# Two expert blocks in one transfer: the PEER tables streamed in 1 MB pieces into three places

## The chip, the core and the metric

The kernel runs on one core of one Trainium2 chip. What counts is device time in microseconds (us) from one launch; the time before is the median of three runs, and lower is better. The core has a matrix engine (TensorE, called PE here), a vector engine (DVE), a scalar engine (ACT), a general engine (POOL) and SyncE (SP), which in this kernel only issues transfers. Sixteen DMA engines move the data of all queues.

## What is computed

One inference step of a two-layer decoder trunk for a prompt of 272 rows (16 meta tokens and 256 tokens) and a sample group of 64 rows, 336 rows in all, width 1024. Layer 0 mixes tokens with a gated recurrence, layer 1 with forgetting attention. After each mixer stands a PEER block, which takes most of the time:

```python
def chunk(xb):
    q = (xb @ w_q).reshape(PEER_CHUNK, PEER_HEADS, D_KEY)
    s1 = jnp.einsum('thc,hkc->thk', q[..., :D_HALF], keys1)
    s2 = jnp.einsum('thc,hkc->thk', q[..., D_HALF:], keys2)
    ...
    sc, j = lax.top_k(cand, PEER_TOPK)
    idx = jnp.take_along_axis(cand_idx, j, axis=-1)
    g = jax.nn.softmax(sc, axis=-1)
    act = jax.nn.gelu(jnp.einsum('thkd,td->thk', u[idx], xb))
    w = (g * act)
    return jnp.einsum('thk,thkd->td', w, v[idx])
```

There are 16384 experts a layer; `u` and `v` hold a row of 1024 float32 for each of them, 64 MB a table and layer. Each row of x picks 16 experts in each of 8 heads, 128 in all.

## The kernel before

The 336 rows lie in three tiles of 128, 128 and 80 rows. The kernel does the PEER block in two ways at once. For tile 0 it gathers the picked rows: POOL issues one indirect transfer of 512 KB for each of the 128 picks (`gather`, L626), first of `u`, then of `v`, into five places (`ROWS`, GRING = 5); DVE takes a dot product with each gathered `u` row (`dot`, L1443) and later adds each weighted `v` row to x (`add_row`, L1451). A place is free when DVE has used it (`rows_used`).

For tiles 1 and 2 (208 rows in layer 0, 192 in layer 1) it computes with all 16384 experts. The tables are streamed in blocks of 128 experts, 512 KB each: 128 blocks of `u`, then 128 of `v`. SP issues them in order (`load_experts`, L497) into a ring of six places (`EXP`, RING = 6). PE's `u_part` (L821) multiplies each `u` block with x, 8 products of 128 columns, and ACT applies gelu into `act` (L1068). Then `scatter` (L834) builds, for four rows of x at a time, the weights of the picked experts from two one-hot tables of POOL (L632) and ACT, and DVE multiplies them into `act` (L1498). Then `v_part` (L847) multiplies each `v` block with `act`, summing over all blocks in the 8 PSUM banks. The result is copied out by ACT and DVE (`y_t`, L989 and L1201), transposed and added to x, with a layer norm.

What sets the order around the change: everything on SP is one queue in program order. For each block SP waits until PE has left the place (`ring_left`: the product's completion in `u_part`, the counter `v_rows_used` in `v_part`), then issues the transfer; PE waits for the place's semaphore `ring_in`. So a block is asked for when PE ends the block six before it. At use 160 of a layer, which is `v` block 32 (NORM_LOAD, `all_experts`), SP first issues two loads of 512 KB, gain and bias of the next layer norm (`load_ln`, L475 and L476), which do not go through the ring. POOL issues the last `u` gathers and the first `v` gathers before it makes the one-hot tables, and DVE does all dots before its share of `scatter`.

Of the kernel before, what the change touches and what calls it, by code (L numbers as in the profile page):

```python
# [12 lines left out]
D = 1024  # L13
# [17 lines left out]
PH, TK, NK = 8, 16, 128  # L31
# [20 lines left out]

N0 = TT
TD = T - N0
RING = 6
USES_A_LAYER = 2 * NK
GRING = 5
GRP = 4
TDS = [sum(RP[layer][1:]) for layer in range(DEPTH)]
# [4 lines left out]
EXP_AFTER = [8, 28, 56]  # L64
SL_AFTER = [64, 100]
GELU_AFTER = 120
NORM_LOAD = 160
EARLY_SUMS = 8


# [128 lines left out]
def trunk(nc, a, o):  # L199
# [4 lines left out]
    def place(name, shape, dt=F32, cell=base):  # L204

        size = 4 * int(np.prod(shape[1:]))
        t = nc.alloc_sbuf_tensor_at(name, shape, dt, offset=cell[0])
        cell[0] += (size + 31) // 32 * 32
        return t
# [3 lines left out]
    XT = place("x_transposed", [128, C, T])  # L213
# [28 lines left out]
    b = [RB0]  # L242
# [9 lines left out]
    c = [RC0]  # L252
# [7 lines left out]


    RING0 = RA0 + 4 * NK * TD
    GRING0 = RING0 + 4 * RING * D
    Z0 = GRING0 + 4 * GRING * D
    ACTS = place("act", [128, NK, TD], cell=[RA0])
    EXP = [place(f"expert_rows{n}", [128, D], cell=[RING0 + 4 * n * D]) for n in range(RING)]
    ROWS = place("gathered_rows", [N0, GRING, D], cell=[GRING0])
    WQ_AT = [[RA0 + 32 * D, RA0 + 48 * D, RING0, GRING0], [RA0 + 16 * D * j for j in range(4)]]
    WQS = [[place(f"peer_w_q{layer}_{j}", [128, C, 512], cell=[WQ_AT[layer][j]]) for j in range(4)] for layer in range(DEPTH)]
# [3 lines left out]
    c = [SCR_AT]  # L273
# [14 lines left out]
    c = [Z0]  # L288
# [16 lines left out]
    b = [RA0]  # L305
# [10 lines left out]
    c = [RC0]  # L316
# [17 lines left out]
    c = [RC0]  # L334
# [33 lines left out]
    ring_in = [sem(f"ring_in{n}") for n in range(RING)]  # L368
# [31 lines left out]
    def ps(name, rows, lo, hi):  # L400
        n = at[name][0]
        return BANK[n][0:rows, lo:hi]
# [20 lines left out]
    def ring_use(layer, use):  # L423
        slot = use % RING
        before = layer * len(range(slot, USES_A_LAYER, RING)) + use // RING
        if use >= RING:
            return slot, before, (layer, use - RING)
        return slot, before, (layer - 1, range(slot, USES_A_LAYER, RING)[-1]) if layer else None

    def ring_left(eng, layer, use):  # L430
        kind, b = divmod(use, NK)
        if kind == 0:
            computed(eng, ("u", layer, b))
        elif b < NK - 1:
            eng.wait_ge(v_rows_used, layer * (NK - 1) + b + 1)
        else:
            computed(eng, ("v", layer, C - 1))

# [8 lines left out]
    def _(sp):  # L447
# [43 lines left out]
        def load_experts(layer, use):  # L491
            slot, before, last = ring_use(layer, use)
            if last:
                ring_left(sp, *last)
            kind, b = divmod(use, NK)
            src = v_dram[layer, b * NK:(b + 1) * NK, :] if kind else u_dram[layer, b]
            sp.dma_start(EXP[slot][:, :], src).then_inc(ring_in[slot], 16)  # L497

        def all_experts(layer, first):
            for use in range(first, USES_A_LAYER):  # L500
                if use == NORM_LOAD:
                    sp.wait_ge(pairs_ready, 2 * NT * (layer + 1))
                    load_ln(2 * layer + 1, a["ln_ffn_g"][layer], a["ln_ffn_b"][layer])
                load_experts(layer, use)
# [16 lines left out]
        sp.dma_start(WFF[:, :, :], wf[:, :, 3 * D:3 * D + H]).then_inc(wff_loaded, 16)  # L521
        sp.dma_start(BF[:, :], a["fox_b_f"].rearrange("l h -> h l")).then_inc(wff_loaded, 16)
        computed(sp, ("q12", 0, 5))
        for use in range(4):
            load_experts(0, use)
        computed(sp, ("s12", 0, 7))
        all_experts(0, 4)

        def load_wf(blk):
            sp.dma_start(WF[:, WF_BLOCKS.index(blk) % 3, :, :], wf[:, :, blk * 512:blk * 512 + 512]).then_inc(wf_loaded[blk], 16)  # L530
# [34 lines left out]
        sp.wait_ge(stored, STORES[0])  # L565
        load_wq(1, range(4))
        load_keys(1)
        for use in range(4):
            load_experts(1, use)
        computed(sp, ("s12", 1, 7))  # L570
        all_experts(1, 4)
        sp.wait_ge(ln_done, NT * 3 + 1)
        store(o["y_sample"].rearrange("b s d -> (b s) d"), X[0:NS, 0, :])
        yp = o["y_prompt"].rearrange("b s d -> (b s) d")
# [138 lines left out]
    def _(pe):  # L713
# [99 lines left out]

        def u_part(layer):
            for b in range(NK):
                slot, before, _ = ring_use(layer, b)
                pe.wait_ge(ring_in[slot], 16 * (before + 1))
                name = ("u", layer, b)
                begin(pe, name)
                for c in range(C):  # L820
                    last = pe.matmul(ps(name, 128, 0, TDS[layer]), lhsT=EXP[slot][:, c * 128:c * 128 + 128], rhs=XT[:, c, N0:N0 + TDS[layer]],  # L821
                                     start=c == 0, stop=c == C - 1)
                done(name, last)
                if b in SL_AFTER:
                    slots_transposed(layer, SL_AFTER.index(b) + 1)
# [12 lines left out]
        def v_part(layer):  # L838
            moved(pe, ("g", layer, GROUPS[layer] - 1))
            for c in range(C):  # L840
                begin(pe, ("v", layer, c))
            for b in range(NK):
                slot, before, _ = ring_use(layer, NK + b)
                pe.wait_ge(ring_in[slot], 16 * (before + 1))
                for c in range(C):
                    name = ("v", layer, c)
                    last = pe.matmul(ps(name, 128, 0, TDS[layer]), lhsT=EXP[slot][:, c * 128:c * 128 + 128], rhs=ACTS[:, b, 0:TDS[layer]],  # L847
                                     start=b == 0, stop=b == NK - 1)
                    if b == NK - 1:
                        done(name, last)  # L850
                if b < NK - 1:
                    last.then_inc(v_rows_used, 1)

        def experts(layer):
# [792 lines left out]
```

## Time and profile before

| | us |
|---|---|
| median of three runs (2558.28 to 2565.78) | 2562.2 |
| the profiled execution, its own time | 2564.6 |
| its span, from the first to the last instruction | 2562.6 |
| PE busy, matmul | 2284.6 |
| DVE busy | 1290.2 |
| POOL busy | 839.8 |
| ACT busy | 428.2 |

The times in the rows further down count from the start of the span. `u_part` runs in layer 0 from 246 to 655 and in layer 1 from 1675 to 2065, `v_part` from 790 to 1152 and from 2209 to 2545. A float32 product stands in the rows as two instructions, so a block of experts is 16 matmul rows. The time to landing of a transfer runs from SP's issue to the last of its completions.

### The profile page before, as it was taken

Reading aid. Unit: us, or ns where it says so; the run is one execution under the profiler, and the core shown is the slowest. Engines: PE = TensorE matmul, PEld = TensorE weight load, DVE = VectorE, ACT = ScalarE, POOL = GpSimd, SP = SyncE. Lnnn points to the kernel's source line nnn. Section 1 sums busy time; section 2 is a strip of 40 time slices with the busy share of each in tenths; the row PEclk is TensorE's granted clock in tenths of the full one; section 3 lists DMA queues with packets and bytes.
Section 4 is the critical chain, followed back from the end, with each engine's and each line's share of the span. In section 5 each row is a group of like instructions: output and inputs, shape, how many; then the busy total and the mean of one; then the engine's idle time right before and its main releaser. Section 6 shows DMA issues by size and latency. Waiting matters only on the chain. (4 is left out here: it accounts for less than half of the span.)

```text
span 2562.6 us, 30810 instructions
## 1 busy us (share of the span) xinstructions
PE 2284.6 (89%) x12223; PEld 2049.5 (80%) x12223; DVE 1290.2 (50%) x2695; ACT 428.2 (17%) x1115; POOL 839.8 (33%) x810
## 2 busy tenths in 40 slices
PE   8899979599578999998989999996949947899997
PEld 5479979599568999993557775996949936899997
DVE  2445766655676555502022213657754467654553
ACT  1402111111582000000111110121101128300000
POOL 2003555534444334200121000155563354433330
PEclk9899989799778999998976769998979977899999
DMA  5412868699506999944432014086869970499994
GB/s 189 153 64 87 325 254 325 246 409 409 203 1 237 409 409 409 353 145 152 141 135 75 17 66 181 1 340 251 315 210 409 408 290 1 175 409 409 409 409 172
DMA packets 180383, 615.04 MB, mean 240 GB/s; under 512 B 19860, under 2 KB 21908, under 8 KB 179984
## 3 DMA queue, kind: packets, MB, share of 16 engines
q1 hardware_dynamic: 101392, 327.75, 33.6%
q0 software_dynamic: 78848, 285.31, 28.9%
q8 instruction: 98, 1.61, 0.3%
q14 instruction: 45, 0.37, 0.0%
HBM read 608.77 MB, written 4.22 MB: 239 GB/s over the span
## 5 line engine op out<-in xcount | busy, mean ns | idle before, releaser
L821 PE MATMUL bank<-x_transposed,expert_rows 128*128 128x208 f32 (+1 forms) x4096 | 703.4, 335 | 33.9 <-ACT act L1068 33.9
L821 PEld LDWEIGHTS bank<-x_transposed,expert_rows 128*128 128x128 f32 x4096 | 701.4, 192 | 34.9 <-issue 34.6
L847 PE MATMUL bank<-act,expert_rows 128*128 128x208 f32 (+1 forms) x4096 | 697.4, 334 | 2.8 <-DVE act L1498 2.8
L847 PEld LDWEIGHTS bank<-act,expert_rows 128*128 128x128 f32 x4096 | 696.2, 191 | 3.9 <-DVE act L1498 3.2
L1443 DVE CUSTOM_DVE_ANT_0 gathered_rows<-gathered_rows,x_nat 128x1024 f32<-128x1024 f32 x256 | 326.8, 1285 | 332.2 <-DMA gathered_rows<-peer_u,gather_idx 331.5
L1451 DVE SCALAR_TENSOR_TENSOR x_nat<-gathered_rows,gather_w,x_nat 128x1024 f32<-128x1024 f32 x256 | 328.9, 1285 | 285.9 <-DMA gathered_rows<-peer_v,gather_idx 283.6
L626 POOL DMA_INDIRECT gathered_rows<-peer_u,gather_idx x256 | 261.3, 1021 | 349.6 <-DVE u_dot_x L1443 260.3
L626 POOL DMA_INDIRECT gathered_rows<-peer_v,gather_idx x256 | 252.7, 987 | 366.9 <-DVE x_nat L1451 344.8
L834 PE MATMUL bank<-hot_a,hot_b 128*128 128x128 f32 x800 | 163.3, 372 | 113.0 <-POOL hot_a L632 113.0
L834 PEld LDWEIGHTS bank<-hot_a,hot_b 128*128 128x128 f32 x800 | 142.1, 268 | 134.3 <-POOL hot_a L632 133.9
L611 POOL TENSOR_TENSOR hit<-hit,top_idx_f 128x1024 f32<-128x1024 f32 (+2 forms) x24 | 60.4, 2516 | 478.4 <-DVE hit L1416 478.4
L1068 ACT ACTIVATE act<-bank 128x208 f32<-128x208 f32 (+1 forms) x256 | 82.1, 342 | 494.1 <-PE bank L821 494.0
L792 PE MATMUL bank<-x_transposed,peer_w_q 128*128 128x128 f32 (+2 forms) x1024 | 148.0, 305 | 3.7 <-ACT x_transposed L989 3.7
L792 PEld LDWEIGHTS bank<-x_transposed,peer_w_q 128*128 128x128 f32 x1024 | 143.7, 191 | 5.4 <-issue 3.5
L632 POOL TENSOR_TENSOR hot_a<-hot_a,slots_t 128x512 f32<-128x512 f32 x100 | 103.9, 1040 | 120.0 <-DVE hot_a L1491 119.9
L1498 DVE TENSOR_TENSOR act<-act,bank 128x512 f32<-128x512 f32 x100 | 104.9, 1049 | 69.2 <-PE bank L834 68.7
L1079 ACT ACTIVATE hot_b<-iota,slots_t 128x128 f32<-128x128 f32 x400 | 127.5, 390 | 51.4 <-PE bank L834 50.5
L998 ACT ACTIVATE ln_std<-ln_mean_var 128x1 f32<-128x1 f32 (+2 forms) x12 | 2.4, 204 | 672.8 <-DVE ln_mean_var L1239 672.8
L614 POOL TENSOR_TENSOR hit<-hit 128x512 f32<-128x512 f32 (+8 forms) x72 | 97.6, 1355 | 5.6
L739 PE MATMUL bank<-fox_w_in,x_transposed 128*128 128x512 f32 (+1 forms) x192 | 84.5, 602 | 0.9 <-DVE x_transposed L1201 0.9
L739 PE MATMUL bank<-x_transposed,rg_w_in 128*128 128x336 f32 x256 | 74.4, 454 | 2.0 <-DMA rg_w_in<-rg_w_in 2.0
L739 PEld LDWEIGHTS bank<-fox_w_in,x_transposed 128*128 128x128 f32 (+1 forms) x192 | 34.5, 180 | 49.7 <-issue 49.5
(239 smaller groups left out, 1692.9 us busy)
## 6 DMA issues: line engine op xcount, KB each, us to landing
expert_rows<-peer_u_t SPq DMA_DIRECT2D x256, 512.0 KB, 7.3
expert_rows<-peer_v SPq DMA_DIRECT2D x256, 512.0 KB, 7.9
peer_w_q<-peer_w_q SPq DMA_DIRECT2D x8, 2048.0 KB, 17.4
fox_w_in<-fox_w_in SPq DMA_DIRECT2D x6, 2048.0 KB, 7.9
rg_w_in<-rg_w_in SPq DMA_DIRECT2D x4, 2048.0 KB, 18.8
rg_w_out<-rg_w_out SPq DMA_DIRECT2D x1, 4096.0 KB, 12.8
gathered_rows<-peer_u,gather_idx POOLq DMA_INDIRECT x256, 10.3
gathered_rows<-peer_v,gather_idx POOLq DMA_INDIRECT x256, 11.1
```

The lines of the kernel that those rows point to most:

```text
L614: steps.add(g.tensor_tensor(eq[:, :, 0:w], eq[:, :, 0:w], eq[:, :, w:2 * w], ALU.add))
L626: g.indirect_dma_start(out=ROWS[:, slot, :], out_offset=None, in_=v_rows if n >= SLOTS else u_rows, in_offset=bass.IndirectOffsetOnAxis(ap ...
L632: g.tensor_tensor(hot, hot, SLT[:, 2, n * GRP:(n + 1) * GRP].unsqueeze(2).to_broadcast([128, GRP, NK]), ALU.mult).then_inc(hot_a_ready, 1)
L739: last = pe.matmul(ps(name, rows, lo, lo + rhs.shape[-1]), lhsT=lhsT, rhs=rhs, start=n == 0, stop=n == len(pairs) - 1)
L792: last = pe.matmul(ps(name, 128, q * wide, (q + 1) * wide), lhsT=WQS[layer][blk][:, c, col:col + 128], rhs=XT[:, c, O[first]:O[first] + wi ...
L821: last = pe.matmul(ps(name, 128, 0, TDS[layer]), lhsT=EXP[slot][:, c * 128:c * 128 + 128], rhs=XT[:, c, N0:N0 + TDS[layer]], start=c == 0, ...
L834: last = pe.matmul(ps(name, 128, q * NK, (q + 1) * NK), lhsT=BHOT[:, n % 2, q, :], rhs=AHOT[:, n % 2, q, :], start=True, stop=True)
L847: last = pe.matmul(ps(name, 128, 0, TDS[layer]), lhsT=EXP[slot][:, c * 128:c * 128 + 128], rhs=ACTS[:, b, 0:TDS[layer]], start=b == 0, sto ...
L1079: ins = act.activation(BHOT[:, n % 2, k, :], IOTA128[:, :], ACT.Square, bias=SLT[:, 3, t:t + 1])
L1443: v.tensor_tensor_reduce(out=ROWS[:, slot, :], in0=ROWS[:, slot, :], in1=X[:, 0, :], scale=1.0, scalar=0.0, op0=ALU.mult, op1=ALU.add, acc ...
L1451: v.scalar_tensor_tensor(out=X[:, 0, :], in0=ROWS[:, slot, :], scalar=W0[:, k:k + 1], in1=X[:, 0, :], op0=ALU.mult, op1=ALU.add).then_inc( ...
L1498: v.tensor_tensor(acts, acts, ps(name, 128, 0, 512).rearrange("p (t a) -> p t a", t=GRP), ALU.mult)\
```

## The change

RING goes from 6 to 3 and PAIR = 2 is new. A use of the ring is now a pair of blocks: 64 uses of `u` and 64 of `v` a layer. A place is 8 KB a partition in place of 4 KB, so the ring covers the same bytes of SBUF. One transfer carries two blocks, 1 MB, still in rows of 4 KB. SP waits until PE has left both blocks of a place; `v_rows_used` counts pairs; PE waits for `ring_in` once a pair. NORM_LOAD goes from 160 to 80, which is the same `v` block. The first loads of a layer, four uses before, are two uses now.

```diff
-RING = 6
-USES_A_LAYER = 2 * NK
+RING = 3
+PAIR = 2
+USES_A_LAYER = 2 * NK // PAIR
...
-NORM_LOAD = 160
+NORM_LOAD = 80
...
-    EXP = [place(f"expert_rows{n}", [128, D], cell=[RING0 + 4 * n * D]) for n in range(RING)]
+    EXP = [place(f"expert_rows{n}", [128, PAIR, D], cell=[RING0 + 4 * n * PAIR * D]) for n in range(RING)]
...
     def ring_left(eng, layer, use):
-        kind, b = divmod(use, NK)
+        kind, b = divmod(use * PAIR + PAIR - 1, NK)
         if kind == 0:
             computed(eng, ("u", layer, b))
         elif b < NK - 1:
-            eng.wait_ge(v_rows_used, layer * (NK - 1) + b + 1)
+            eng.wait_ge(v_rows_used, layer * (NK // PAIR - 1) + b // PAIR + 1)
...
-            kind, b = divmod(use, NK)
-            src = v_dram[layer, b * NK:(b + 1) * NK, :] if kind else u_dram[layer, b]
-            sp.dma_start(EXP[slot][:, :], src).then_inc(ring_in[slot], 16)
+            kind, b = divmod(use * PAIR, NK)
+            if kind == 0:
+                src = u_dram[layer, b:b + PAIR].rearrange("b p x -> p b x")
+            else:
+                src = v_dram[layer, b * NK:(b + PAIR) * NK, :].rearrange("(b p) d -> p b d", p=NK)
+            sp.dma_start(EXP[slot][:, :, :], src).then_inc(ring_in[slot], 16)
...
             for b in range(NK):
-                slot, before, _ = ring_use(layer, NK + b)
-                pe.wait_ge(ring_in[slot], 16 * (before + 1))
+                slot, before, _ = ring_use(layer, (NK + b) // PAIR)
+                if b % PAIR == 0:
+                    pe.wait_ge(ring_in[slot], 16 * (before + 1))
...
-                if b < NK - 1:
+                if b % PAIR == PAIR - 1 and b < NK - 1:
                     last.then_inc(v_rows_used, 1)
```

On SP, in `v_part` of layer 0 around the two layer norm loads, this stands before (the numbers 92 to 97 are the six places of the ring):

```order
L497 DMA expert_rows_94<-peer_v 128x1024 [waits v_rows_used]
L497 DMA expert_rows_95<-peer_v 128x1024 [waits v_rows_used]
L475 DMA ln_gain<-ln_ffn_g 128x1024 [waits ln_done,pairs_ready]
L476 DMA ln_bias<-ln_ffn_b 128x1024
L497 DMA expert_rows_96<-peer_v 128x1024 [waits v_rows_used]
L497 DMA expert_rows_97<-peer_v 128x1024 [waits v_rows_used]
```

and this after (92 to 94 are the three places):

```order
L501 DMA expert_rows_92<-peer_v 128x2x1024 [waits v_rows_used]
L501 DMA expert_rows_93<-peer_v 128x2x1024 [waits v_rows_used]
L476 DMA ln_gain<-ln_ffn_g 128x1024 [waits ln_done,pairs_ready]
L477 DMA ln_bias<-ln_ffn_b 128x1024
L501 DMA expert_rows_94<-peer_v 128x2x1024 [waits v_rows_used]
L501 DMA expert_rows_92<-peer_v 128x2x1024 [waits v_rows_used]
```

The two loads keep their place in the stream of blocks: between `v` blocks 31 and 32 before, between the pairs 30/31 and 32/33 after.

On PE, at the first blocks of `v_part` in layer 0, this stands before, from the second block on:

```order
L847 MATMUL bank<-act,expert_rows_95 128x208 [waits ring_in3]
L847 MATMUL bank<-act,expert_rows_95 128x208 x7
L847 MATMUL bank<-act,expert_rows_96 128x208 [waits ring_in4]
L847 MATMUL bank<-act,expert_rows_96 128x208 x7
L847 MATMUL bank<-act,expert_rows_97 128x208 [waits ring_in5]
L847 MATMUL bank<-act,expert_rows_97 128x208 x7
```

and this after, from the second pair on:

```order
L853 MATMUL bank<-act,expert_rows_94 128x208 [waits ring_in2]
L853 MATMUL bank<-act,expert_rows_94 128x208 x15
L853 MATMUL bank<-act,expert_rows_92 128x208 [waits ring_in0]
L853 MATMUL bank<-act,expert_rows_92 128x208 x15
L853 MATMUL bank<-act,expert_rows_93 128x208 [waits ring_in1]
L853 MATMUL bank<-act,expert_rows_93 128x208 x15
```

The products are the same and in the same order; every second wait is gone, and the place is given back after 16 products, where it was after 8.

## Rows read from the trace of the kernel before

**Rows 1.** Waits of PE and its weight load: us in total, times, longest us.

```profile
PE bank L834 <- POOL hot_a L632: 113.0, 83, 34.5
...
PEld bank L847 <- DMA expert_rows<-peer_v: 0.6, 2, 0.3
```

**Rows 2.** Timeline: start us, us, what, [idle before <-releaser]; v_part and the copy behind it.

```profile
790.41 361.83 PE L847 MATMUL bank<-act,expert_rows 128*128 128x208 f32 x2048 [1.49 <-DVE act L1498]
...
1149.88 1.36 DVE L1201 COPY y_t<-bank 128x208 f32<-128x208 f32 x4 [67.98 <-PE bank L847]
...
2209.32 335.55 PE L847 MATMUL bank<-act,expert_rows 128*128 128x192 f32 x2048 [1.30 <-DVE act L1498]
...
2542.70 1.29 DVE L1201 COPY y_t<-bank 128x192 f32<-128x192 f32 x4 [25.74 <-PE bank L847]
```

**Rows 3.** Windows: us, then PE, PEld, DVE, ACT, POOL busy (x), clock, DMA share, GB/s.

```profile
860.00:940.00 80.00, 80.00 (x457) 80.00 (x456) 41.14 (x33) 0.00 (x0) 29.97 (x32) 1.00 1.03 408
2230.00:2280.00 50.00, 50.00 (x310) 50.00 (x309) 24.68 (x20) 0.00 (x0) 18.74 (x20) 1.00 1.03 408
2300.00:2500.00 200.00, 200.00 (x1232) 200.00 (x1232) 99.88 (x78) 0.00 (x0) 73.18 (x78) 1.00 1.03 409
...
1950.00:2050.00 100.00, 100.00 (x617) 99.71 (x616) 48.11 (x78) 13.03 (x40) 37.12 (x40) 1.00 1.03 409
```

**Rows 4.** Expert blocks' time to landing, issued in 840:860, 2250:2278, 1930:2040, last 1085:1135.

```profile
DMA to landing us min/median/max: 6.7/7.1/7.8
...
DMA to landing us min/median/max: 7.7/7.9/8.0
...
DMA to landing us min/median/max: 7.3/8.0/8.5
...
DMA to landing us min/median/max: 3.1/3.2/3.6
```

**Rows 5.** Timeline of SP's issues around the layer norm loads, layer 0, then layer 1.

```profile
865.31 0.33 SPq L497 DMA_DIRECT2D expert_rows<-peer_v  x1
865.74 0.38 SPq L475 DMA_DIRECT2D ln_gain<-ln_ffn_g  x1
866.16 0.43 SPq L476 DMA_DIRECT2D ln_bias<-ln_ffn_b  x1
868.12 20.02 SPq L497 DMA_DIRECT2D expert_rows<-peer_v  x8
...
2279.18 0.33 SPq L497 DMA_DIRECT2D expert_rows<-peer_v  x1
2279.61 0.38 SPq L475 DMA_DIRECT2D ln_gain<-ln_ffn_g  x1
2280.03 0.44 SPq L476 DMA_DIRECT2D ln_bias<-ln_ffn_b  x1
2281.78 19.04 SPq L497 DMA_DIRECT2D expert_rows<-peer_v  x8
```

**Rows 6.** Time to landing: gain issued 865.74, block issued 868.12; gain 2279.61, block 2281.78.

```profile
DMA to landing us min/median/max: 9.2/9.2/9.2
...
DMA to landing us min/median/max: 12.0/12.0/12.0
...
DMA to landing us min/median/max: 10.0/10.0/10.0
...
DMA to landing us min/median/max: 12.9/12.9/12.9
```

**Rows 7.** Timeline of PE around a pause in u_part of layer 0.

```profile
344.77 5.79 PE L821 MATMUL bank<-x_transposed,expert_rows 128*128 128x208 f32 x32
364.95 11.25 PE L821 MATMUL bank<-x_transposed,expert_rows 128*128 128x208 f32 x48 [14.39 <-ACT act L1068]
```

**Rows 8.** Windows (columns as in rows 3) inside that pause and just after it.

```profile
353.10:364.90 11.80, 0.00 (x0) 0.00 (x0) 11.59 (x44) 2.03 (x4) 0.00 (x0) 0.50 0.43 172
364.90:370.20 5.30, 5.25 (x15) 5.15 (x16) 5.30 (x12) 1.56 (x7) 4.48 (x3) 0.50 0.00 0
```

More of the change, by code:

```diff
@@ L262, in trunk @@
     RING0 = RA0 + 4 * NK * TD
-    GRING0 = RING0 + 4 * RING * D
+    GRING0 = RING0 + 4 * RING * PAIR * D
     Z0 = GRING0 + 4 * GRING * D
     ACTS = place("act", [128, NK, TD], cell=[RA0])
-    EXP = [place(f"expert_rows{n}", [128, D], cell=[RING0 + 4 * n * D]) for n in range(RING)]
+    EXP = [place(f"expert_rows{n}", [128, PAIR, D], cell=[RING0 + 4 * n * PAIR * D]) for n in range(RING)]
     ROWS = place("gathered_rows", [N0, GRING, D], cell=[GRING0])
@@ L523, in _ @@
         computed(sp, ("q12", 0, 5))
-        for use in range(4):
+        for use in range(2):
             load_experts(0, use)
         computed(sp, ("s12", 0, 7))
-        all_experts(0, 4)
+        all_experts(0, 2)
         def load_wf(blk):
@@ L567, in _ @@
         load_keys(1)
-        for use in range(4):
+        for use in range(2):
             load_experts(1, use)
         computed(sp, ("s12", 1, 7))
-        all_experts(1, 4)
+        all_experts(1, 2)
         sp.wait_ge(ln_done, NT * 3 + 1)
@@ L815, in u_part @@
             for b in range(NK):
-                slot, before, _ = ring_use(layer, b)
-                pe.wait_ge(ring_in[slot], 16 * (before + 1))
+                slot, before, _ = ring_use(layer, b // PAIR)
+                if b % PAIR == 0:
+                    pe.wait_ge(ring_in[slot], 16 * (before + 1))
                 name = ("u", layer, b)
@@ L820, in u_part @@
                 for c in range(C):
-                    last = pe.matmul(ps(name, 128, 0, TDS[layer]), lhsT=EXP[slot][:, c * 128:c * 128 + 128], rhs=XT[:, c, N0:N0 + TDS[layer]],
+                    last = pe.matmul(ps(name, 128, 0, TDS[layer]), lhsT=EXP[slot][:, b % PAIR, c * 128:c * 128 + 128], rhs=XT[:, c, N0:N0 + TDS[layer]],
                                      start=c == 0, stop=c == C - 1)
@@ L842, in v_part @@
             for b in range(NK):
-                slot, before, _ = ring_use(layer, NK + b)
-                pe.wait_ge(ring_in[slot], 16 * (before + 1))
+                slot, before, _ = ring_use(layer, (NK + b) // PAIR)
+                if b % PAIR == 0:
+                    pe.wait_ge(ring_in[slot], 16 * (before + 1))
                 for c in range(C):
                     name = ("v", layer, c)
-                    last = pe.matmul(ps(name, 128, 0, TDS[layer]), lhsT=EXP[slot][:, c * 128:c * 128 + 128], rhs=ACTS[:, b, 0:TDS[layer]],
+                    last = pe.matmul(ps(name, 128, 0, TDS[layer]), lhsT=EXP[slot][:, b % PAIR, c * 128:c * 128 + 128], rhs=ACTS[:, b, 0:TDS[layer]],
                                      start=b == 0, stop=b == NK - 1)
```

## The prediction

> **What bounds the kernel now.** I read the waits of PE first. In all of the expert work PE waits for a table transfer twice, 0.6 us together [rows 1]; its long wait is at the scatter, for POOL's one-hot table, 34.5 us at once and 113.0 in total [rows 1]. So the transfers that the change makes larger are hidden today, and there is next to nothing to win on PE. Then the timeline around `v_part`: PE runs the 128 `v` blocks without a break, 361.83 us in layer 0 and 335.55 us in layer 1, and DVE idles 67.98 and 25.74 us until the last sum is there [rows 2]. So in `v_part` the path to the end goes over PE alone: what PE loses there the kernel loses. Before the scatter it goes the other way: PE waits for POOL, which waits for DVE's dots, which wait for gathers; what PE loses in the last part of `u_part` is covered by the 34.5 us (in layer 1).
>
> Third, the windows: the DMA engines are full while gathers and blocks run together, 408 to 409 GB/s [rows 3]. Last, landings: a block lands 3.2 us after its issue when it is alone, but 7.1 us in layer 0 and 7.9 in layer 1 beside the gathers [rows 4]. The question is how much of that cover is left.
>
> **The cover before and after.** PE's time for a block: in layer 0, 8 issues take 20.02 us with the last one's 0.33 in it [rows 5], so 19.69/7 = 2.81 us; in layer 1, 1232 matmul rows in 200 us [rows 3], 16 a block, give 2.60 us. Before, a block is asked for when the block six earlier ends and is needed five blocks later: 14.05 and 13.0 us. A check from the trace: in layer 1 a block landed after 12.9 us [rows 6], and this is where PE waited 0.3 us twice [rows 1]; so some 0.2 us of the 13.0 go into the handover. After the change a pair is asked for when the pair three earlier ends and is needed two pairs later, four blocks: 11.25 - 0.2 = 11.05 us in layer 0, and 10.4 - 0.2 = **10.2 us** in layer 1. The bytes ahead are the same; the time is one block shorter, and the transfer is longer.
>
> How long does 1 MB take to land in a full stretch? The nearest row is the layer norm gain, 512 KB issued right behind a block in the same queue: counted from that block's issue it lands after 865.74 + 9.2 - 865.31 = 9.6 us in layer 0 and 2279.61 + 10.0 - 2279.18 = 10.4 us in layer 1 [rows 5, 6]. Each further 512 KB adds about 2.6 us (from the gain to the block after the bias, two transfers: 868.12 + 12.0 - 874.94 = 5.18). That is half of the 409 GB/s, the other half being the gathers'.
>
> **Part 1, steady streaming.** In layer 0, 9.6 is under 11.05, even with the spread of the blocks (6.7 to 7.8, plus 2.6: 9.3 to 10.4): nothing. In layer 1, 10.4 stands against 10.2: the loop of a place (landing, pair, handover) is 0.2 us longer than the 15.6 us that PE needs for three pairs. `v_part` is full from about 2219 to 2505, 286/15.6 = 18 loops, so 3.7 us. But each wait lets the queue drain a little, as in layer 0, where fewer bytes a microsecond are asked for and 9.6 us is enough; I take half, **+2 us**, with 0 (9.6 everywhere) and 17 us (the longest landing in layer 1, 8.5 + 2.6 = 11.1, so 0.9 us in each of 18 loops) as ends.
>
> **Part 2, the layer norm loads.** They put 1 MB into SP's queue ahead of the pair 32/33, as before ahead of block 32. Before, block 32 of layer 0 landed at 868.12 + 12.0 = 880.1 and was needed at 865.31 + 6 x 2.81 - 0.2 = 882.0: hidden. Now the transfer ahead of the loads carries one block more and so does the pair itself, two times 2.56 us (512 KB at half of 409 GB/s) later: 885.2. PE waits 885.2 - 882.0 = **3.2 us**. In layer 1: landing 2281.78 + 12.9 + 5.1 = 2299.8, needed at 2279.18 + 6 x 2.60 - 0.2 = 2294.6: **5.2 us**. The pairs behind are 5.12 us apart in the queue, PE needs one every 5.2 or 5.62 us, so the wait comes once a layer. The spread of a landing, 7.7 to 8.0 or 6.7 to 7.8, makes each wait uncertain by 1 us. Behind PE's waiting product stand only products of `v_part`; DVE and ACT wait for the last of them anyway.
>
> **Part 3, the clock after a wait.** In a pause of 14.39 us that begins at 350.6 [rows 7] the granted clock is at 0.50, so 1.2 GHz, from 353.1 on, and stays there for 5.3 us after PE starts again [rows 8]; PE then does half its work, 2.65 us lost. The clock fell 2.5 us into that pause. A wait of 5.2 us should bring it down, one of 3.2 us may not: I take **+2.6 us** for layer 1 and nothing for layer 0; ends 0 and 5.3.
>
> **Part 4, `u_part`.** In layer 1 its blocks land after 7.3 to 8.5 us [rows 4], so pairs after 9.9 to 11.1 against 10.2. PE falls behind by the same 0.2 us a loop, halved as in part 1: some 1 to 2 us by its end. That is inside the 34.5 us. DMA stays full, so what the blocks take later the gathers take earlier: 2 us at 512 KB a 2.60 us are 0.4 MB, 0.8 gathers, and a dot takes 1.23 us of DVE (48.11 us for 78 rows, two rows a dot [rows 3]): **-1 us** at the scatter; at most -5 (0.9 us in each of 10 loops: 9 us, 3.6 gathers, 1.23 us each). In layer 0 nothing.
>
> **Part 5, the rest.** Half the semaphore waits and issues go: PE's products run back to back at 2.81 and 2.60 us with the waits in, and SP's queue is idle most of the time, so 0. The first pairs of a layer are issued as early as the first blocks were; 0.
>
> Sum: 2 + 3.2 + 5.2 + 2.6 - 1 = +12.0 us. On the profiled execution, 2564.6, that is 2576.6; it stood 2.4 above the median, so I forecast 2562.2 + 12.0 = **2574.2 us**. Ends of the terms together: about +3 and +33.
>
> **A rule against the trace.** The stretches with blocks and gathers together move 408 to 409 GB/s with transfers of 512 KB [rows 3]. The Trainium skill, page "DMA: Bandwidth & Descriptors", section "Bandwidth", advises to batch transfers to at least 1 MiB, for three quarters of the peak. By that rule the change would be a gain; a rate of 409 with half that size speaks against it, since several transfers are in flight at once.
>
> **The rivals.** (a) *Larger transfers move more bytes a second.* Then gathers run ahead, the dots end sooner and PE's wait at the scatter shrinks, in layer 1 by 34.5 us at the most. Half of that would be 17 us; against the 8.4 us of part 2: 2562 - 17 + 8 = 2553. This is what the page's rule would do. Against it: the rate does not move between the windows. 6 in 100.
> (b) *Not slower: what `v_part` loses comes back before the scatter.* If pairs land late in both `u_part`s, the gathers take the room, and each scatter starts up to 5 us sooner. Then 12 + 1 - 10 = +3, 2565. It decides from about 9 us of delay in each `u_part`. For it: DVE waits on gathers all through. Against: in layer 0 the pairs land in time. With waits of part 2 at the lower end and no fallen clock also close to here: 22 in 100.
> (c) *Streaming is bound by latency in layer 1.* If a pair takes 11.1 us throughout, part 1 is 17 and not 2: 2589. For it: 8.5 us is seen in `u_part`. Against: `v_part` shows 8.0 at the most. 13 in 100.
> (d) *The transfer isn't one of 1 MB on all engines.* If half the engines carried it, each pair would last twice as long and layer 1 would lose over 5 us in each of 18 loops, over 2650. The issue still has 128 partitions outermost and rows of 4 KB: 3 in 100.
>
> **How the numbers follow.** The forecast has the remaining 56 in 100. I count 0.3%, 7.7 us, as what a measurement of this kernel can tell from no change. Slower by more: nearly all of the forecast (52), (c) and (d): 0.65 after rounding down. Within: (b) and the forecast's lower edge: 0.27. Faster: (a) and a little of (b): 0.08. For 8 in 10 the range goes from 2558, within (b), to 2588, which takes in most of (c).
>
> **What would show it.** In the trace after: one wait of PE at `v` pair 32/33 for the expert transfer, 2 to 4 us in layer 0 and 4 to 6 in layer 1; a granted clock of 0.50 behind the one in layer 1; pairs landing after 9.3 to 10.6 us in full stretches; short waits of PE for pairs in layer 1 only; DMA still at 409 GB/s; the wait at the scatter of layer 1 about as long as before. If PE doesn't wait at pair 32/33, part 2 is wrong, and with it the forecast; if the wait recurs at pair after pair, (c) holds.

## The result, and the profile after

The changed kernel takes 2573.75 us, median of five runs (2572.33 to 2577.91), against 2562.2 before: a ratio of 1.0044 with a 95% interval of 1.0028 to 1.0060. In a second comparison with other runs (below) it was 1.0046 [1.0031, 1.0062]. So it is slower by 11.5 us; 2574.2 was forecast. The profiled execution took 2572.33 us with a span of 2570.4.

First the waits of PE, where the forecast looked for its proof (total us, times, longest us). The changed kernel, products:

```profile
PE bank L839 <- POOL hot_a L636: 108.0, 83, 31.3
...
PE bank L853 <- DMA expert_rows<-peer_v: 8.6, 4, 4.0
```

and its weight loads (the same wait reads some tenths longer here, 4.3 us against 4.0), first in `v_part` of layer 0 (784 to 1160), then in that of layer 1 (2200 to 2560):

```profile
PEld bank L853 <- DMA expert_rows<-peer_v: 4.3, 1, 4.3
...
PEld bank L853 <- DMA expert_rows<-peer_v: 7.7, 10, 3.9
```

Before, all waits for `v` transfers were 0.6 us together [rows 1]. Now there is one long wait in each layer, 4.3 and 3.9 us, and nine short ones in layer 1, 7.7 - 3.9 = 3.8 us in total. The wait for POOL's one-hot table at the scatter is still there, 31.3 us in layer 1 against 34.5.

The timeline shows where they lie (start, duration, work, idle time before and what ended it): PE in the two `v_part`s, and the copy on DVE that waits for the last sum.

```profile
784.55 90.26 PE L853 MATMUL bank<-act,expert_rows 128*128 128x208 f32 x512 [1.40 <-DVE act L1504]
878.85 271.77 PE L853 MATMUL bank<-act,expert_rows 128*128 128x208 f32 x1536 [4.03 <-DMA expert_rows<-peer_v]
...
1148.26 1.36 DVE L1207 COPY y_t<-bank 128x208 f32<-128x208 f32 x4 [76.91 <-PE bank L853]
...
2208.16 38.99 PE L853 MATMUL bank<-act,expert_rows 128*128 128x192 f32 x224 [1.40 <-DVE act L1504]
2247.33 47.07 PE L853 MATMUL bank<-act,expert_rows 128*128 128x192 f32 x288 [0.17 <-DMA expert_rows<-peer_v]
2298.03 201.52 PE L853 MATMUL bank<-act,expert_rows 128*128 128x192 f32 x1216 [3.62 <-DMA expert_rows<-peer_v]
2500.35 52.27 PE L853 MATMUL bank<-act,expert_rows 128*128 128x192 f32 x320 [0.80 <-DMA expert_rows<-peer_v]
...
2550.45 1.29 DVE L1207 COPY y_t<-bank 128x192 f32<-128x192 f32 x4 [39.89 <-PE bank L853]
```

A block is 16 rows, so the break after 512 rows in layer 0 (and after 224 + 288 in layer 1) is at block 32, the pair 32/33 behind the layer norm loads. `v_part` is 366.06 and 344.45 us long from first to last product, against 361.83 and 335.55 [rows 2]: +4.2 and +8.9, **13.1 us**. DVE, which has nothing else to do at that point, idles 76.91 and 39.89 us, against 67.98 and 25.74.

The transfers behind those waits: SP's timeline around the layer norm loads, layer 0 and layer 1.

```profile
857.97 0.37 SPq L501 DMA_DIRECT2D expert_rows<-peer_v  x1
858.43 0.41 SPq L476 DMA_DIRECT2D ln_gain<-ln_ffn_g  x1
...
863.60 34.22 SPq L501 DMA_DIRECT2D expert_rows<-peer_v  x6
...
2278.83 0.37 SPq L501 DMA_DIRECT2D expert_rows<-peer_v  x1
...
2284.03 21.54 SPq L501 DMA_DIRECT2D expert_rows<-peer_v  x4
```

And the landings, from the views of line L501: the pairs issued at 863.60 and 2284.03, then the pairs in full stretches of layer 0 (900 to 1000) and layer 1 (2230 to 2279, 2305 to 2500 and, in `u_part`, 1930 to 2040), and last pairs that have the DMA engines to themselves (1085 to 1135).

```profile
DMA to landing us min/median/max: 15.2/15.2/15.2
DMA to landing us min/median/max: 14.0/14.0/14.0
...
DMA to landing us min/median/max: 9.1/9.3/10.4
DMA to landing us min/median/max: 9.1/9.6/10.5
DMA to landing us min/median/max: 7.2/9.9/11.1
DMA to landing us min/median/max: 9.3/10.2/10.8
...
DMA to landing us min/median/max: 4.7/4.9/5.2
```

These answer [rows 4 to 6]: a pair lands after 9.3 to 10.2 us where a block took 7.1 to 8.0, and after 4.9 where a block alone took 3.2. The pair behind the loads lands 863.60 + 15.2 - 857.97 = 20.8 us after the issue of the pair ahead of them (19.2 in layer 1); the block there took 880.1 - 865.3 = 14.8.

Last, windows of the changed kernel (PE, PEld, DVE, ACT and POOL busy, granted clock, DMA share, GB/s): the wait of layer 0, what follows it, the same of layer 1, and a full stretch.

```profile
874.85:878.84 3.99, 0.00 (x0) 0.00 (x0) 1.41 (x2) 0.00 (x0) 1.80 (x2) 0.94 1.03 411
878.85:881.90 3.05, 3.05 (x9) 2.95 (x10) 1.48 (x2) 0.00 (x0) 1.01 (x2) 0.52 1.02 408
881.90:886.00 4.10, 4.10 (x26) 4.10 (x25) 2.37 (x2) 0.00 (x0) 1.12 (x2) 1.00 1.02 409
...
2298.03:2301.70 3.67, 3.67 (x12) 3.67 (x13) 1.89 (x2) 0.00 (x0) 1.16 (x2) 0.54 1.03 411
2301.70:2305.00 3.30, 3.30 (x21) 3.30 (x21) 1.28 (x1) 0.00 (x0) 1.53 (x2) 1.00 1.02 407
...
1950.00:2050.00 100.00, 99.32 (x606) 97.66 (x605) 49.97 (x81) 13.03 (x40) 38.22 (x40) 1.00 1.03 409
```

Behind both waits the granted clock is at about 0.5, so 1.2 GHz, and PE gets through 9 rows in 3.05 us and 12 in 3.67 where it does 26 in 4.10 at full clock. From its first product to the next pair's, the pair behind each wait took 1.5 and 1.8 us longer than an undisturbed pair: that is the work lost. During the waits the DMA engines are as full as ever, 411 GB/s, and in the full stretch of `u_part` they move 409, as before [rows 3]. The transfers are bigger; the bytes a second are not more.

### The profile page after: what moved, and what is told of

Same layout as the page of the kernel before. It is cut to its first block and busy times, and to the rows that moved or that the text cites. A ratio compares the mean times of both kernels' runs of the same rounds, so it can differ in the third digit from the quotient of the medians.

```text
span 2570.4 us, 30426 instructions
## 1 busy us (share of the span) xinstructions
PE 2290.5 (89%) x12223; PEld 2049.9 (80%) x12223; DVE 1293.0 (50%) x2695; ACT 428.2 (17%) x1115; POOL 850.9 (33%) x810
## 5 line engine op out<-in xcount | busy, mean ns | idle before, releaser
L630 POOL DMA_INDIRECT gathered_rows<-peer_u,gather_idx x256 | 268.4, 1048 | 339.1 <-DVE u_dot_x L1449 246.1
L743 PE MATMUL bank<-x_transposed,rg_w_in 128*128 128x336 f32 x256 | 72.7, 446 | 1.6 <-DVE x_transposed L1207 1.6
## 6 DMA issues: line engine op xcount, KB each, us to landing
peer_w_q<-peer_w_q SPq DMA_DIRECT2D x8, 2048.0 KB, 17.6
gathered_rows<-peer_u,gather_idx POOLq DMA_INDIRECT x256, 10.2
```

Of the source, the lines that this page charges most:

```text
L630: g.indirect_dma_start(out=ROWS[:, slot, :], out_offset=None, in_=v_rows if n >= SLOTS else u_rows, in_offset=bass.IndirectOffsetOnAxis(ap ...
L743: last = pe.matmul(ps(name, rows, lo, lo + rhs.shape[-1]), lhsT=lhsT, rhs=rhs, start=n == 0, stop=n == len(pairs) - 1)
```

## Experiments

Eleven runs beside the first profiles of the two kernels. The stretches that they are judged by, in us, read from the first and last rows of each stretch in the timelines. "To scatter" is the time from the first product of `u_part` to the first of the scatter, which the gathers and DVE's dots set (in layer 1 of the kernel before `u_part` begins at 1672.2, not at 1675).

| kernel | ratio [95%] | to scatter 0 | v_part 0 | to scatter 1 | v_part 1 |
|---|---|---|---|---|---|
| before | | 426.0 | 361.8 | 427.7 | 335.6 |
| before again | 0.9994 [0.9985, 1.0002] | 423.8 | 362.3 | 428.3 | 335.2 |
| after | 1.0044 [1.0028, 1.0060] | 422.4 | 366.1 | 429.8 | 344.5 |
| after again | 1.0046 [1.0031, 1.0062] | 423.3 | 367.5 | 427.2 | 345.7 |
| five places of 4 KB | 1.0019 [1.0010, 1.0029] | 424.1 | 363.2 | 427.5 | 339.9 |
| after, pairs as two halves | 1.0000 [0.9991, 1.0008] | 427.1 | 363.1 | 425.5 | 339.4 |
| after, LN loads before scatter | 1.0024 [1.0014, 1.0034] | 425.0 | 362.0 | 433.4 | 337.5 |
| after, LN loads in scatter | 0.9999 [0.9990, 1.0009] | 423.0 | 360.3 | 426.3 | 339.3 |
| four places of 8 KB | 0.9976 [0.9966, 0.9987] | 419.7 | 360.4 | 427.0 | 335.2 |
| the same again | 0.9979 [0.9967, 0.9991] | 419.6 | 362.9 | 424.3 | 334.9 |
| four places, halves | 0.9983 [0.9972, 0.9994] | 422.4 | 361.9 | 426.3 | 334.6 |
| eight places of 4 KB | 0.9993 [0.9983, 1.0003] | 423.9 | 362.0 | 427.1 | 334.8 |
| the same again | 0.9995 [0.9984, 1.0007] | 425.2 | 361.9 | 428.6 | 334.5 |

The theory tested: what the change costs is PE's waits in `v_part`, and they come of two things, a block less of cover and a transfer that lands later. Rivals: the size alone; the cover alone; something outside `v_part`.

### The kernel before and the changed one, run again

Both unchanged. They tell how far a term repeats.

> The kernel before, unchanged, as a second look at it. Both theories: the same time, 2562 us (2558 to 2567). What it is for is the length of each stage: v_part of the two layers should come out again at 361.8 and 335.6 us within 0.5 us, while the time up to the first u_part and u_part itself may move by some us from look to look (246.3 and 408.8 before, 243.4 and 404.1 in the changed kernel). If u_part of layer 0 comes out at 408 to 410 again, the 4.7 us that the changed kernel had less there are its gain and not chance.

> The changed kernel once more, unchanged, for how far its terms repeat. Expected: v_part 366 +/- 0.7 us and 344.5 +/- 1, the waits of 8.6 us for matmuls and 12 us for weight loads on peer_v repeated within 2 us in all, the clock at 0.5 behind both long waits; the first u_part between 401 and 409 us (the kernel before gave 408.8 and 405.6 in two runs); ratio 1.003 to 1.006. If the first u_part is again 4 us or more under the kernel before and the time between its start and the 55th dot product again near 226.6 us, the large transfers do shorten the pick bursts; if it is near 229 to 231.6, that was spread.

`v_part` of the kernel before repeats within 0.5 us, that of the changed one within 1.4: the two long waits are there again (3.5 and 4.6 us for PE), with the short ones in layer 1. PE's timeline of the changed kernel's second run, from the two long waits on:

```profile
881.77 272.03 PE L853 MATMUL bank<-act,expert_rows 128*128 128x208 f32 x1536 [3.51 <-DMA expert_rows<-peer_v]
2300.51 33.77 PE L853 MATMUL bank<-act,expert_rows 128*128 128x192 f32 x192 [4.61 <-DMA expert_rows<-peer_v]
```

`u_part` of layer 0 took 405.6 us in the kernel before this time, so most of the 4.7 us that the changed kernel had less there was spread. The time to the scatter moves by 0.5 to 2.6 us from one execution to the next of the same kernel, so a single pair of profiles can't price a term there.

### Less cover, same transfers: five places of 4 KB

```
-RING = 6
+RING = 5
```

(in the kernel before; the gathered rows stay where they were)

> The kernel before, with five places of 4 KB in place of six for the ring of table blocks: single-block transfers of 512 KB as before, and four blocks of cover as the changed kernel has, so that only the cover is changed and not the size of a transfer. Theory (the price of the change is the lost cover: a transfer lands after its use when its landing takes longer than the blocks ahead of it are computed, four blocks here): the block behind the LN loads, which took 12.0 us (layer 0) and 12.9 us (layer 1) to land in the kernel before, meets a cover of 11.05 and 10.2 us: a wait of about 1.0 and 2.7 us there, v_part 362.5 to 363.5 and 338 to 340.5, other waits for expert_rows under 1 us each; ratio 1.001 to 1.002. The difference to the changed kernel (366.1 and 344.5) is then the larger transfer's later landing. Rival (the size alone is the price, cover is not scarce at 512 KB): v_part 361.8 and 335.5, ratio 1.000. Rival (cover alone is the whole price): v_part 366 and 344, ratio 1.004.

The timeline of PE in the two `v_part`s:

```profile
789.09 92.21 PE L847 MATMUL bank<-act,expert_rows 128*128 128x208 f32 x512 [1.38 <-DVE act L1498]
881.95 270.35 PE L847 MATMUL bank<-act,expert_rows 128*128 128x208 f32 x1536 [0.65 <-DMA expert_rows<-peer_v]
...
2209.01 85.39 PE L847 MATMUL bank<-act,expert_rows 128*128 128x192 f32 x512 [1.30 <-DVE act L1498]
2297.39 251.55 PE L847 MATMUL bank<-act,expert_rows 128*128 128x192 f32 x1536 [2.98 <-DMA expert_rows<-peer_v]
```

The landings of the block behind the loads, layer 0 and layer 1:

```profile
DMA to landing us min/median/max: 11.8/11.8/11.8
DMA to landing us min/median/max: 13.3/13.3/13.3
```

With four blocks of cover the block behind the loads is late by 0.65 and 2.98 us: 11.8 - 11.05 = 0.75 and 13.3 - 10.2 = 3.1 by the cover arithmetic of the prediction. This kernel has no other wait for a `v` transfer. The longer wait brings the clock down as well, as the window behind it shows (columns as above):

```profile
2297.39:2301.70 4.31, 4.31 (x16) 4.31 (x17) 2.57 (x2) 0.00 (x0) 1.34 (x2) 0.61 1.03 410
2301.70:2305.00 3.30, 3.30 (x21) 3.30 (x21) 1.28 (x1) 0.00 (x0) 1.41 (x2) 0.99 1.02 407
```

16 rows where 27 would fit at the rate of the second window: 1.8 us lost. So a block of cover alone costs `v_part` some 1.2 and 4.5 us, and neither rival holds: it is not nothing, and it is not all.

### Smaller transfers, same places: each pair as two halves

```
-            sp.dma_start(EXP[slot][:, :, :], src).then_inc(ring_in[slot], 16)
+            for half in range(PAIR):
+                src = ...
+                sp.dma_start(EXP[slot][:, half, :], src).then_inc(ring_in[slot * PAIR + half], 16)
```

(in the changed kernel; PE waits for each half by itself)

> The changed kernel with its three places of two blocks, asked for as before two blocks at a time, but each pair in two transfers of 512 KB on semaphores of their own, so that PE waits for the first block alone. Theory (a pair's first block waits for the second one's bytes): the first block lands 2.6 us sooner; the waits of 4.0 and 3.6 us at pair 32/33 become 1.4 and 1.0, the short waits between go, the clock doesn't fall; v_part about 362 and 337 us, time 2565 us (2561 to 2569). Rival (asking for two blocks at once, with one block less of cover, is what costs): no change against the changed kernel, 2572 to 2576 us.

```profile
884.35 270.35 PE L849 MATMUL bank<-act,expert_rows 128*128 128x208 f32 x1536 [0.61 <-DMA expert_rows<-peer_v]
...
2296.24 251.55 PE L849 MATMUL bank<-act,expert_rows 128*128 128x192 f32 x1536 [2.75 <-DMA expert_rows<-peer_v]
```

PE's timeline from the one wait of each `v_part`: 0.61 and 2.75 us, the same two waits as with five places of 4 KB, and none besides. The places, the loads and the moments of issue are the changed kernel's; only PE need not wait for the second 512 KB before it starts on the first. The expectation of 1.4 and 1.0 us missed in layer 1: the long wait there is only 0.9 us shorter than the changed kernel's first one, the low clock stays behind it, and `v_part` is 339.4 us where 337 was expected; what goes is every short wait. So what the size adds in `v_part` is the difference of the changed kernel's two profiles to these two kernels: 366.8 - 363.2 = **3.6 us** in layer 0, 345.1 - 339.7 = **5.4 us** in layer 1. The cover's part is 363.2 - 362.1 = **1.1** and 339.7 - 335.4 = **4.3**. Of 14.4 us, 9.0 are size and 5.4 are cover. The clock at which `v_part` begins blurs this in layer 0: the first pair took 5.70 us in the changed kernel's first profile, at full clock, and 7.18 to 7.65 in the other five. With the first pair left out, the size adds 4.7 and 5.2 us and the cover 0.9 and 4.3. The split holds for three places; with one more (below) the size costs `v_part` next to nothing. The two kernels' ratios stand 0.2% apart with equal `v_part`s; what makes that is not settled.

### The layer norm loads elsewhere

```
-NORM_LOAD = 80
+NORM_LOAD = 67
```

(in the changed kernel: the loads go ahead of the first `v` pair that has to wait for a place, before the scatter)

> The changed kernel, with the two layer norm loads issued at use 67 in place of 80, that is ahead of the first pair which waits for v_part, while the scatter runs and the DMA engines are idle. Theory (the loads in front of pair 32/33 are most of the loss): PE's waits of 4.0 and 3.6 us and the fallen clock behind them go; v_part falls from 366.1 to about 361 and from 344.5 to about 339 us, and the time from 2573.75 to about 2564 us (2561 to 2567). Rival (the loss is spread over the streaming, a little at each pair): v_part falls by under 2 us a layer and the time stays at 2570 or more.

PE in layer 0: first product of the scatter, and `v_part`; then the first product of the scatter of layer 1.

```profile
669.94 3.78 PE L839 MATMUL bank<-hot_a,hot_b 128*128 128x128 f32 x16 [20.39 <-POOL hot_a L636]
...
788.24 362.00 PE L853 MATMUL bank<-act,expert_rows 128*128 128x208 f32 x2048 [1.41 <-DVE act L1504]
...
2103.87 3.78 PE L839 MATMUL bank<-hot_a,hot_b 128*128 128x128 f32 x16 [35.51 <-POOL hot_a L636]
```

`v_part` did what the theory said, 362.0 and 337.5 us: without the loads in front of it the pair 32/33 is in time. But the kernel gained only about half of what was expected (1.0024; 2564 us would have been 1.0007), because the statement that the DMA engines are idle at the new position was wrong: gathers that POOL issues before its one-hot tables still run there, and the scatter waits for them. It starts 2.2 us later in layer 0 (425.0 against a mean of 422.8) and 4.9 in layer 1 (433.4 against 428.5). The same products of the changed kernel, layer 0 and layer 1, waited less:

```profile
665.79 3.78 PE L839 MATMUL bank<-hot_a,hot_b 128*128 128x128 f32 x16 [18.26 <-POOL hot_a L636]
2098.29 3.79 PE L839 MATMUL bank<-hot_a,hot_b 128*128 128x128 f32 x16 [31.26 <-POOL hot_a L636]
```

In layer 0 the loads are issued 1.2 us behind the last dot, so it is the first `v` gathers that run beside them: from the last dot to the first table 20.0 us pass, against 17.6 in both profiles of the changed kernel. In layer 1 four `u` gathers are still to be issued; from the last of them to the first table 26.3 us pass, against 24.2 and 23.9. So some 2 us a layer show behind the loads; the rest of the 4.9 lies ahead of that point, and one profile can't tell it from spread. The loads were moved once more, into the scatter, where those gathers are done:

```
+                    computed(sp, ("g", layer, 8))
```

(ahead of the loads, on SP, with `NORM_LOAD = 67`)

> The changed kernel, with the LN weight loads issued inside the scatter (ahead of the first pair of v blocks that has to wait for a free place, and after the ninth gather of the scatter has been consumed), so that they share their bytes with nothing but the table pairs that are issued at the scatter's end. Theory (the second and longer wait of each v_part, 4.0 us and 3.6 us, is made by the LN loads that stand ahead of one pair in the same queue; and what the earlier position, before the scatter, cost was the gathers that it shared the DMA engines with): v_part 362.0 +/- 0.7 us in layer 0 and 337.5 +/- 1 in layer 1, no wait for expert_rows over 1 us, and the chain from the start of u_part to the start of the scatter as in the changed kernel (422.4 and 429.8, +/- 3): the kernel 7 to 11 us under the changed one, ratio to the kernel before 0.999 to 1.002. Rival (any LN load ahead of the scatter's end costs the gathers as much as it saves in v_part): ratio about 1.0024, with the loss in the scatter or ahead of it. Rival (the wait at that pair is not the LN loads' but the pair's own late issue): v_part stays at 366 and 344.

```profile
668.94 3.78 PE L840 MATMUL bank<-hot_a,hot_b 128*128 128x128 f32 x16 [18.19 <-POOL hot_a L637]
...
786.91 360.34 PE L854 MATMUL bank<-act,expert_rows 128*128 128x208 f32 x2048 [1.30 <-DVE act L1505]
...
2094.36 3.79 PE L840 MATMUL bank<-hot_a,hot_b 128*128 128x128 f32 x16 [30.48 <-POOL hot_a L637]
```

That is the timeline of PE as above; and this the window of the first products of layer 1's `v_part`:

```profile
2205.25:2209.20 3.95, 3.95 (x13) 3.95 (x14) 3.64 (x4) 0.00 (x0) 2.46 (x2) 0.51 0.05 8
```

Now both hold: the scatters start as early as in the changed kernel (423.0 and 426.3) and the two waits are gone. The kernel is level with the one before, 0.9999 [0.9990, 1.0009], 0.45% better than the changed one: the pair behind the layer norm loads carries most of the loss, 12.2 of the 14.4 us in `v_part` (11.2 of 15.1 with the first pairs left out). Layer 0 came out 1.7 us under its 362.0, its first pair at full clock. Layer 1 missed its 337.5 by 1.8 us. Its `v_part` begins with the clock at 0.51 for 3.95 us, and its first pair takes 2.0 us longer for it; with the loads before the scatter it began at full clock. The kernel before begins its own in the same way:

```profile
2209.32:2212.00 2.68, 2.68 (x8) 2.68 (x9) 2.47 (x3) 0.00 (x0) 1.47 (x1) 0.50 0.02 6
```

So what is left in layer 1, 339.3 against 335.4 us, is the short waits: twelve, 4.6 us in all for the weight loads, 0.8 us at the longest.

### More bytes ahead

```
-RING = 3
+RING = 4
```

(in the changed kernel), and in the kernel before `RING = 6` to `RING = 8`, the same 32 KB a partition; and the four places once more with each pair in two halves, as above.

> The changed kernel with four places of two blocks in place of three, so that a pair is needed six blocks after it is asked for, not four. Theory (what was lost is cover): six blocks are 16.9 and 15.6 us less 0.2, the landings behind the layer norm loads were 15.2 and 13.95, so every wait of PE for tables goes; v_part 361.8 and 335.6 us, time 2562 us (2558 to 2566). Rival (the 1 MB transfers themselves cost, by the way they share the DMA engines with the gathers): the time stays above 2568 us, with the loss outside PE's waits for tables.

> The kernel before, with eight places of 4 KB in place of six: single-block transfers of 512 KB, and as many bytes of lookahead as the changed kernel with four places of 8 KB (which was 0.24% under the kernel before). It tells whether that gain comes of the lookahead or of the 1 MB transfers. Theory 1 (lookahead: more of the table is brought in before the pick bursts' gathers want the DMA engines): first u_part 400 to 403 us, v_part 360.3 to 361 and 335.2, ratio 0.996 to 0.999. Theory 2 (the 1 MB transfers themselves shorten the bursts, by fewer of them standing beside the gathers): first u_part 405 to 409 as in the kernel before, ratio 0.9990 to 1.0005, since the kernel before has next to no wait for tables left to gain.

> Four places of 8 KB, asked for a pair at a time, but each pair as two transfers of 512 KB, one behind the other: against four places with 1 MB transfers (ratio 0.9976, first u_part 401.7 us, DVE's waits for peer_u gathers in 246 to 475 us 67.3 us) only the size of a transfer is changed, with the same bytes ahead and the same moments of issue. Theory (the larger transfers themselves let the gathers of layer 0's pick bursts through sooner): ratio 0.999 to 1.000, first u_part 405 to 408 us, DVE's gather waits 73 to 77 us, as in all five kernels with 512 KB transfers so far; v_part as with eight places, 360.5 to 362 and 335. Rival (the gain comes of asking a pair at a time with four places): ratio 0.997 to 0.998, u_part 401 to 403 us, gather waits 67 to 70 us.

> Four places of 8 KB with 1 MB transfers once more, for how far its gain repeats beside the runs with 512 KB transfers. Expected if the gain is real: ratio 0.9966 to 0.9985, first u_part under 404 us, DVE's gather waits in 246 to 475 us under 71 us, v_part 360.3 to 362 and 335.2, no wait for expert_rows over 0.5 us. If it was spread: ratio 0.999 or more, u_part 404 to 406 us.

> Eight places of 4 KB with 512 KB transfers once more, beside four places of 8 KB on the same chip. Expected if transfers of 1 MB are worth something of themselves: 0.1 to 0.2% slower than four places of 8 KB, ratio to the kernel before 0.9985 to 1.000, first u_part 405 to 409 us. If lookahead alone counts: the two within 0.05% of each other.

With four places next to no wait for a transfer is left in `v_part` (none in the first run, 0.3 us once in the second), although the loads stand where they did:

```profile
783.32 360.35 PE L853 MATMUL bank<-act,expert_rows 128*128 128x208 f32 x2048 [1.40 <-DVE act L1504]
2200.94 335.19 PE L853 MATMUL bank<-act,expert_rows 128*128 128x192 f32 x2048 [1.30 <-DVE act L1504]
```

That confirms the cover arithmetic from the other side: a pair now has six blocks of cover, 16.7 and 15.4 us. The second run's 362.9 us in layer 0 differs from the first's 360.4 by the clock of its first pair, which took 8.21 us in place of 5.70. And the kernel is faster than the one before, twice: 0.9976 and 0.9979; the first median, 2556.55 us, lies under the 2558 to 2566 that were expected. Eight places of 512 KB hold the same bytes and give 0.9993 and 0.9995, both with intervals that take in no change. So the bytes ahead alone are not the gain. The difference lies before the scatter, and DVE's waits for the gathers of the dots in 246 to 475 show it (total, times, longest). Eight places of 4 KB, then four places in halves, then four places with 1 MB (the second run of the first and of the last):

```profile
DVE gathered_rows L1443 <- DMA gathered_rows<-peer_u,gather_idx: 74.8, 30, 16.7
```

```profile
DVE gathered_rows L1445 <- DMA gathered_rows<-peer_u,gather_idx: 72.3, 25, 16.9
```

```profile
DVE gathered_rows L1449 <- DMA gathered_rows<-peer_u,gather_idx: 67.0, 23, 16.5
```

In seven profiles with transfers of 512 KB this wait is 72.3 to 76.9 us, in six with 1 MB 67.0 to 72.7. With the same places and the same moments of issue, 1 MB goes with 3 to 5 us less of it: 71.2 and 72.7 against 76.1 in halves with three places, 67.3 and 67.0 against 72.3 with four. The end of layer 0's last dot, counted from the first product of `u_part`, says the same: 403.7 and 404.6 us against 408.5 with three places, 400.8 and 400.6 against 403.5 with four, while single blocks stand at 406.8 to 408.1. So both the size and the fourth place seem to bring the dots forward, though each kernel with halves has one profile only. In the time this is not resolved: of the three kernels that ran side by side, twelve runs each, the medians are 2557.73 (1 MB), 2559.67 (halves) and 2563.67 (eight places), and the ratio of the halves, 0.9983 [0.9972, 0.9994], lies between the two values that the expectation offered, its interval nearly that of 1 MB. How much of the gain comes of the size and how much of asking for pairs in four places is open, and so is the mechanism; in full stretches of `v_part` the DMA engines move 409 GB/s in all three.

## Why the prediction was right

The forecast, 2574.2 or +12.0, met 2573.75 or +11.5, inside its range of 2558 to 2588, and the mechanism was the one described; but several terms were mis-sized and cancelled, so that the two agree to half a microsecond is luck.

| step | forecast | measured |
|---|---|---|
| 1, steady streaming in layer 1 | +2 (0 to 17) | +3.5 (8.9 - 3.6 - 1.8) |
| 2, layer norm loads | +3.2, +5.2 | +4.0, +3.6 (again: 3.5, 4.6) |
| 3, clock after a wait | 0, +2.6 | +1.5, +1.8 |
| 4, `u_part`, to scatter | 0, -1 | -2.1, +0.5 (means of two) |
| 5, the rest | 0 | -1.5 in `v_part` of layer 0 (below) |

- **What bounds the kernel** held: the whole loss is in `v_part`, where PE alone is on the path. The waits for `u` transfers are lost in the wait at the scatter: in layer 1 PE's `u_part` is 398.5 and 395.5 us long, against 393.3 and 393.4 in the kernel before, its longest wait for the one-hot table falls from 34.5 and 34.9 to 31.3 and 31.7, and the scatter starts only 0.5 us later in the mean.
- **The cover** (11.05 and 10.2 us) is the step that the runs bear out best: it gives the waits of five places of 4 KB to 0.15 us, and no wait with six blocks of cover.
- **Part 1**: pairs in layer 1 land after 9.6 to 10.2 us in the median against 10.2 of cover, 10.4 was forecast. There are nine short waits, not one in each of 18 loops; that the queue drains after a wait fits the 9.9 us (7.2 to 11.1) of 2305 to 2500, but no run tests it. The term was +3.5 and not +2, near the 3.7 that stood there before it was halved; with the layer norm loads moved into the scatter, +3.9 stayed in layer 1.
- **Part 2**: right place, both layers. The landing was put at 885.2 - 865.3 = 19.9 us behind the pair ahead of the loads and was 20.8 in layer 0; in layer 1 20.6 was forecast and 19.2 measured. Taking all later transfers at half of 409 GB/s is good to 1.4 us in 20. The second measurement gave 3.5 and 4.6, so a good part of that is spread.
- **Part 3** was wrong in layer 0: a wait of 4 us did bring the clock down, and five places of 4 KB and the halves show it behind 2.98 and 2.75 us too; the prediction's own row, a fall 2.5 us into a pause, spoke for it in both layers. And the price was too high in layer 1: the 5.3 us at half clock of [rows 8] followed a pause of 14.4 us; behind the waits here the low clock is seen for 3.05 and 3.67 us. The two errors cancel, 3.3 against 2.6.
- **Part 4**: the sign was right and the layer was not. It is layer 0 that starts its scatter sooner, about 2 us, with its last dot at 403.7 and 404.6 us in place of 408.1 and 406.8; layer 1 shows nothing beyond its spread.
- **The medians and the profile**: the terms in `v_part`, -1.6 to the scatters, come to 13.1 - 1.6 = 11.5 us for the first pair of profiles. In them the +4.2 of layer 0 is 4.2 for the wait (4.03 us idle, and rows that follow each other without one overlap by 0.16) + 1.5 for the clock less 1.5: its first pair ran at full clock, 5.70 us, while in the kernel before, whose `v_part` began at the low clock, it took 7.18; in the changed kernel's second run it took 7.35, hence 367.5. So that credit does not repeat in the same kernel. The spans differ by 7.8 only: the start and the stretch between the layers were 2.9 and 2.1 us shorter in this execution and the scatters 1.2 longer; none of them is touched by the change, and other kernels have 518.6 to 520.4 us for the latter with 512 KB and 517.7 to 520.8 with 1 MB.
- **The sum** has two slips that don't move the forecast: with its own 1 us of uncertainty on each wait the lower end is +1.4, not about +3, and in part 4 9 us at 512 KB a 2.60 us are 3.5 gathers, not 3.6.

Of the rivals, (a), that larger transfers move more bytes a second, fails on the rate: 407 to 411 GB/s in full stretches of both kernels. But a part of what it would do exists: with the cover restored, four places of 1 MB made the kernel 0.2% faster, with shorter waits for gathers and no higher rate in the full stretches; the same places in halves of 512 KB gave 0.17%, so the share of the size is not shown. The Trainium skill, page "DMA: Bandwidth & Descriptors", section "Bandwidth", asks for at least 1 MiB a transfer; no run here shows a gain in rate from it, and with three places the kernel lost 0.44%. (b), the loss coming back before the scatter, happened for 1.6 of 13 us. (c), a wait in every loop, is excluded by nine waits of 3.8 us in all. (d) is excluded by the landing of 4.9 us alone, 1.7 more than for half the size.

## What to carry to other kernels

With a fixed buffer, larger transfers shorten the lead: n places of one block give a transfer n - 1 blocks of compute to land in, and n/2 places of two blocks give it n - 2, while the transfer itself lands later; compare both with the slowest landing in the stretch, which is the one behind something else in the same queue. If there is room, add a place: here four places of two blocks were 0.17 to 0.24% faster than six of one, as one transfer or as two halves. If not, move the foreign transfer out of the queue's tight stretch, but to a point where no critical gather runs. The rate in full stretches, read before the change, told here that larger transfers had no bandwidth to gain.

## What the runs showed of the hardware

- A pause of PE of 3.6 to 4.0 us, in full load before and after, was followed in the changed kernel's profile by 3 to 3.7 us at a granted clock of 0.5 and cost 1.5 to 1.8 us of work beside the pause; in its second run pauses of 3.5 and 4.6 us cost 1.8 and 2.4. Pauses of 2.98 us (five places of 4 KB) and 2.75 us (halves) cost 1.8 us each. Five places of 4 KB in layer 0 paused for 0.65 us, and the granted clock stayed at 1.00.
- Two transfers of 512 KB on one place, used in order, wait as little as single blocks do: 0.61 and 2.75 us against 0.65 and 2.98. It is the completion that PE waits for, not the amount asked for at once, that made 1 MB later.
- With layer norm loads of 1 MB in all issued while gathers were on the path, the first one-hot table came some 2 us later behind those gathers in each layer (20.0 against 17.6 us, 26.3 against 24.2 and 23.9), though the loads use another queue.
- Equal bytes ahead did not give equal times: 32 KB a partition as four transfers of 1 MB was 0.16 to 0.17% faster than as eight of 512 KB in both comparisons, with intervals that just overlap. As eight halves of 512 KB in the four places it was 0.12% faster than as eight single blocks, with intervals that overlap more.
